# Solving the 8-row blocks of a delta head's inverse on VectorE instead of reaching them by products on TensorE

**Profiler page.** One profiled execution on the slowest core, in us unless ns is written; L12 is line 12 of the kernel. 1 busy time (PEld: TensorE's weight loads), 2 busy tenths in 40 slices (PEclk: granted clock), 3 DMA queues, 4 the chain that ended last, 5 costly groups with the idle time before them and its releaser, 6 DMA issues.

```text
span 4826.9 us, 66035 instructions
## 1 busy us (share of the span) xinstructions
PE 4642.5 (96%) x24602; PEld 4186.0 (87%) x24602; DVE 2780.6 (58%) x4289; ACT 1655.7 (34%) x2209; POOL 2414.5 (50%) x1220
## 2 busy tenths in 40 slices
PE   3899999999999999999989999999999999999998
PEld 2788887788888888878859999999999999999997
DVE  7343422555555554254555688777772666666664
ACT  2322221444444444222233333322323333333333
POOL 2333333322232222333434688877775767767663
PEclk7999999999999999999999999999999999999999
DMA  9487778878777666567645566599996888888883
GB/s 368 159 269 251 252 237 286 286 252 257 250 249 251 221 221 200 210 246 242 258 153 196 185 200 207 177 325 356 355 354 239 292 307 323 302 315 311 308 322 124
DMA packets 370464, 1244.73 MB, mean 258 GB/s; under 512 B 47712, under 2 KB 113376, under 8 KB 313088
## 3 DMA queue, kind: packets, MB, share of 16 engines
q1 hardware_dynamic: 242576, 834.77, 51.2%
q0 software_dynamic: 49152, 268.67, 14.8%
q10 hardware_dynamic: 78576, 139.36, 8.3%
HBM read 1039.48 MB, written 201.59 MB: 257 GB/s over the span
## 4 chain that ended last, share of the span: by engine, by line
PE 53%; issue 35%; POOL 8%; DMA 1%; DVE 1%; ACT 1%; POOLq 0%; ACTq 0%; SPq 0%; DVEq 0%
PE bank L1047 7%; PE bank L1051 7%; PE bank L1049 7%; PE bank L1134 7%; PE bank L1136 7%; PE bank L1135 7%; POOL lo L641 7%; PE bank L730 3%; PE bank L732 3%; PE bank L734 3%; POOL lo L651 1%; PE bank L744 1%; POOL G_d L689 1%; DMA half<-ada_late 0%; DMA cf<-act_d 0%
## 5 line engine op out<-in xcount | busy, mean ns | idle before, releaser
L641 POOL TENSOR_TENSOR lo<-raw,hi 128x2048 fp32r<-128x2048 f32 x168 | 772.4, 4598 | 1632.6 <-ACT hi L1193 1632.6
L651 POOL TENSOR_TENSOR lo<-raw,hi 128x1024 fp32r<-128x1024 f32 x376 | 905.0, 2415 | 453.2 <-ACT hi L1510 449.4
L730 PE MATMUL bank<-xh,hi 128*128 128x512 f32 x2336 | 980.1, 420 | 17.4 <-POOL lo L641 9.7
L734 PE MATMUL bank<-xh,lo 128*128 128x512 f32 x2336 | 918.0, 393 | 0.0
L732 PE MATMUL bank<-xl,hi 128*128 128x512 f32 x2336 | 915.6, 392 | 0.0
L1510 ACT ACTIVATE hi<-raw 128x1024 fp32r<-128x1024 f32 x528 | 546.9, 1057 | 928.2 <-PE bank L1051 764.8
L1047 PE MATMUL bank<-xh,hi 128*128 128x384 f32 (+1 forms) x2176 | 740.9, 341 | 18.1 <-DVE xl L1788 8.8
L1051 PE MATMUL bank<-xh,lo 128*128 128x384 f32 (+1 forms) x2176 | 737.0, 339 | 0.0
L1049 PE MATMUL bank<-xl,hi 128*128 128x384 f32 (+1 forms) x2176 | 736.8, 339 | 0.0
L1134 PE MATMUL bank<-CH,hi 128*128 128x384 f32 x2048 | 692.6, 338 | 4.7 <-POOL lo L651 3.8
L1136 PE MATMUL bank<-CH,lo 128*128 128x384 f32 x2048 | 686.9, 335 | 0.0
(11 more groups left out here) (319 smaller groups left out, 6499.7 us busy)
## 6 DMA issues: line engine op xcount, KB each, us to landing
raw<-stream SPq DMA_DIRECT2D x528, 512.0 KB, 5.9
raw<-stream SPq DMA_DIRECT2D x168, 1024.0 KB, 6.9
turn_in<-stream SPq DMA_DIRECT2D x256, 512.0 KB, 5.8
rows_d<-turn_out SPq DMA_DIRECT2D x512, 256.0 KB, 5.5
half<-ada_late SPq DMA_DIRECT2D x128, 512.0 KB, 4.6
arow<-stream SPq DMA_DIRECT2D x32, 1024.0 KB, 5.8
G_d<-dn_zero ACTq DMA_DIRECT2D x16, 1536.0 KB, 6.7
act_d<-etile ACTq DMA_DIRECT2D x128, 192.0 KB
```

Source lines behind the costliest of these rows:

```text
L641: nc.gpsimd.tensor_tensor(lo[s][:, :], raw[s][:, :], hi[s][:, :].bitcast(F32), ALU.subtract).then_inc(raw_used[s], 1)
L651: nc.gpsimd.tensor_tensor(lo_h[slot], raw_h[h % 4], hi_h[slot].bitcast(F32), ALU.subtract).then_inc(f_lo[h % 4], 1)
L730: nc.tensor.matmul(out, hi[slot][:, w], at_k(x[0], k), start=(k == 0), stop=False, skip_group_check=True)
L734: mm = nc.tensor.matmul(out, lo[slot][:, w], at_k(x[0], k), start=False, stop=(k == KT - 1), skip_group_check=True)
```

**Starting point.**

| What | Value |
|---|---|
| time, median of 3 | 4825.44 us (4824.29 to 4831.65) |
| span of the profiled execution | 4826.9 us |
| TensorE busy | 4642.5 us, 96% of the span |
| VectorE busy | 2780.6 us, 58% |
| ScalarE busy | 1655.7 us, 34% |
| GpSimd busy | 2414.5 us, 50% |
| chain that ended last | TensorE 53%, issue 35%, GpSimd 8% |
| mean transfer rate | 258 GB/s |

**Computes.**

```python
def gated_delta_rule(q, k, v, g, beta):
    ...
    gam = jnp.cumsum(gc, axis=-1)
    diff = gam[..., :, None] - gam[..., None, :]
    decay = jnp.where(i >= j, jnp.exp(jnp.where(i >= j, diff, 0.0)), 0.0)
    kb = kc * bc[..., None]
    lmat = jnp.where(i > j, jnp.einsum('nbhid,nbhjd->nbhij', kb, kc) * decay, 0.0)
    rhs = jnp.concatenate([vc * bc[..., None], kb * jnp.exp(gam)[..., None]], axis=-1)
    sol = lax.linalg.triangular_solve(lmat, rhs, left_side=True, lower=True, unit_diagonal=True)
    u, w = sol[..., :dv], sol[..., dv:]
    qk = jnp.einsum('nbhid,nbhjd->nbhij', qc, kc) * decay
    ...
    def step(state, inp):
        v_new = u_c - jnp.einsum('bhck,bhkv->bhcv', w_c, state)
        o = jnp.einsum('bhck,bhkv->bhcv', qd_c, state) + jnp.einsum('bhij,bhjv->bhiv', qk_c, v_new)
        state = state * cd_c[..., None, None] + jnp.einsum('bhck,bhcv->bhkv', kd_c, v_new)
        return state, o
```

**Modification.** The levels begin at 8-row blocks. VectorE computes these blocks by forward substitution, row by row, for all 64 blocks of a head at once (`solve_blocks`); TensorE then transposes the result and ScalarE copies it. Levels 0 and 1 are gone, and the four that are left take other steps. The exponentials and decay factors of a head (`decay_terms`, `decays`, `decay_factors`) move ahead to its own gate unit; the values' transposes wait for the beta factor, because its column of exponentials lies in the same bank. Keys' product comes before the queries'. The output of a head moves one unit later, and the turns are dealt out 3, 3, 2, 2 over the units instead of 2, 3, 3, 2 where a head has ten.

```diff
+SOLVED = 8
+FIRST_LEVEL = 2
+UPDATES = LEVELS - 1 - FIRST_LEVEL
+LEVEL_FIRST = (1, 11), (2, 0), (2, 6), (2, 11)
+LEVEL_SECOND = (1, 13), (2, 2), (2, 8), (2, 13)
...
-C_MANY = TURN_A + TURN_G + TURN_0
-C_FEW = C_MANY + MANY * MANY_HEADS
+MANY_PAIRS, FEW_PAIRS = 5, 2
+C_ONE = TURN_A + TURN_G + TURN_0
+C_MANY = C_ONE + FEW
+C_FEW = C_MANY + 2 * MANY * MANY_PAIRS
...
+        known = place("dn_known", [P, 4 * SOLVED, 32], F32, at_known)
+        masked = place("dn_masked", [P, 4, P // SOLVED + 1, SOLVED], F32, at_known + 4 * T * 4 - 4 * (P + SOLVED) * 4)
+        solved = bank[6][:, 0:P].rearrange("p (c n) -> p c n", c=4)
+        egc = bank[6][:, T - 4:T]
+        terms = place("dn_terms", [P, 4, 32 // SOLVED, SOLVED], F32, r1 + 3 * T * 4 + 512)
+        packed_l = place("dn_packed", [P, 4, SOLVED], F32, r1 + 3 * T * 4 + 1024)
+        one32 = place("dn_one32", [P, 32], F32, r1 + 3 * T * 4 + 1344)
+        minus = place("dn_minus", [P, P], F32, r1 + 3 * T * 4 + 1472)
+        inside = place("dn_inside", [P, P], F32, offset["acst"] + 4 * T * 4)
...
-            return range(*((0, 2), (2, 5), (5, 8), (8, 10))[j] if n == MANY else (2 * j, 2 * j + 2))
+            return range(*((0, 3), (3, 6), (6, 8), (8, 10))[j] if n == MANY else (2 * j, 2 * j + 2))
 
         def turns_between(n, j):
 
-            return ((0, 1, 2, 0) if n == MANY else (0, 0, 1, 0))[j]
+            return ((0, 1, 1, 0) if n == MANY else (0, 0, 1, 0))[j]
...
+                    if j == 1 and s is not None:
+                        sp.wait_ge(d_done, h - 1 + ONE)
+                        sp.dma_start(y_d[:, bass.ds(h - 2, 1), :].rearrange("p a t -> p (a t)"), yrow[s][:, :]
+                                     ).then_inc(s_kept, 16)
...
                 if j == 0 and k == 0:
                     pe.wait_ge(d_nrm, h * 2 + 2)
                     for c in range(4):
-                        mm = nc.tensor.matmul(bank4[3][:, c, :], cc(dk[p], c), cc(dq[p], c), start=True, stop=True,
+                        mm = nc.tensor.matmul(bank4[4][:, c, :], cc(dk[p], c), cc(dk[p], c), start=True, stop=True,
                                               skip_group_check=True)
                     mm.then_inc(d_p1, 1)
                     for c in range(4):
-                        mm = nc.tensor.matmul(bank4[4][:, c, :], cc(dk[p], c), cc(dk[p], c), start=True, stop=True,
+                        mm = nc.tensor.matmul(bank4[3][:, c, :], cc(dk[p], c), cc(dq[p], c), start=True, stop=True,
                                               skip_group_check=True)
                     mm.then_inc(d_p1, 1)
                     for c in range(4):
                         mm = nc.tensor.transpose(bank4[5][:, c, :], cc(dk[p], c), ident)
                     mm.then_inc(d_p1, 1)
                     pe.wait_ge(bank_free[0], h * 2 + (B_DN // 2 + 2))
+                    pe.wait_ge(d_bb, h * 2 + 1)
                     for c in range(4):
                         mm = nc.tensor.transpose(bank4[6][:, c, :], cc(dv[p], c), ident)
                     mm.then_inc(d_p1, 1)
-                if j == 0 and k == 12:
-                    pe.wait_ge(d_b0, h + 1)
+                if j == 1 and k == 6:
+                    pe.wait_ge(d_x, h * (UPDATES + 1) + 1)
+                    pe.wait_ge(d_kv, h + 1)
                     for c in range(4):
-                        mm = nc.tensor.transpose(bank4[3][:, c, :], cc(bt[0], c), ident)
-                    mm.then_inc(d_b0t, 1)
-                if j in (1, 2) and k in (0, 6, 11):
-                    lv = 3 * (j - 1) + (0, 6, 11).index(k)
-                    pe.wait_ge(d_x, h * LEVELS + lv + 1)
-                    pe.wait_ge(d_bt, h * (LEVELS - 1) + lv + 1)
+                        mm = nc.tensor.transpose(bank4[5][:, c, :], cc(XT, c), ident)
+                    mm.then_inc(d_xt, 1)
+                if (j, k) in LEVEL_FIRST:
+                    lv = FIRST_LEVEL + LEVEL_FIRST.index((j, k))
+                    if lv == FIRST_LEVEL:
+                        pe.wait_ge(d_xc, h + 1)
+                    pe.wait_ge(d_x, h * (UPDATES + 1) + lv - FIRST_LEVEL + 1)
+                    pe.wait_ge(d_bt, h * UPDATES + lv - FIRST_LEVEL + 1)
                     for c in range(4):
                         if lv < LEVELS - 2:
                             mm = nc.tensor.matmul(packed(bank[3], c, lv), cc(bt[(lv + 1) % 2], c),
@@ -943,12 +964,12 @@
                         else:
                             mm = nc.tensor.matmul(bank4[3][:, c, :], cc(bt[(lv + 1) % 2], c), cc(X, c), start=True,
                                                   stop=True, skip_group_check=True)
-                    if 0 < lv < LEVELS - 1:
+                    if lv > FIRST_LEVEL:
                         for c in range(4):
                             mm = nc.tensor.transpose(bank4[6][:, c, :], cc(X, c), ident)
                     mm.then_inc(d_t1, 1)
-                if j in (1, 2) and k in (2, 8, 13):
-                    lv = 3 * (j - 1) + (2, 8, 13).index(k)
+                if (j, k) in LEVEL_SECOND:
+                    lv = FIRST_LEVEL + LEVEL_SECOND.index((j, k))
...
-                if j < 2:
-                    copy_level(h, 3 * j)
+                if j == 1:
+                    copy_level(h, FIRST_LEVEL + 1)
                 if j == 2:
                     copy_values(h, 0)
 
+            def decays(h):
+
+                act.wait_ge(d_bc, (h + 1) * 32)
+                nc.scalar.activation(eg[:, :], BG[:, :], ACT.Exp).then_inc(d_eg, 1)
+                act.wait_ge(d_dd, h + 1)
+                nc.scalar.activation(dec[:, :], dec[:, :], ACT.Exp).then_inc(d_dec, 1)
+                act.wait_ge(d_kc, h + 1)
+                step(nc.scalar.activation(kcol[:, :], kcol[:, :], ACT.Exp))
+                nc.scalar.activation(egc, gcol[:, :], ACT.Exp).then_inc(d_egc, 1)
+                step.sync()
+
+            def copy_inverse(h):
+
+                act.wait_ge(d_xt, h + 1)
+                nc.scalar.activation(X[:, :], bank[5][:, :], ACT.Copy).then_inc(d_xc, 1)
...
+                    if j == 1 and not first:
+                        copy_inverse(h - 1)
                     if j in (1, 2):
                         root_qk(h, j - 1)
+                    if j == 1 and not first:
+                        copy_level(h - 1, FIRST_LEVEL)
 
                     if j == 0:
                         act.wait_ge(bank_free[1], h * 2 + B_DN // 2)
                     if not first:
                         ahead_of_unit(h - 1, j)
+                    if j == 3:
+                        decays(h)
...
-                if lv < LEVELS - 2:
+                if FIRST_LEVEL < lv < LEVELS - 2:
                     v.tensor_tensor(r4(bt[lv % 2]), bank4[4], level(lv + 2), ALU.mult).then_inc(d_bt, 1)
-                dve.wait_ge(d_xx, h * (LEVELS - 1) + lv + 1)
-                dve.wait_ge(d_x, h * LEVELS + lv + 1)
+                dve.wait_ge(d_xx, h * UPDATES + lv - FIRST_LEVEL + 1)
+                dve.wait_ge(d_x, h * (UPDATES + 1) + lv - FIRST_LEVEL + 1)
...
+            def decay_terms(h):
+
+                for x, n in ((bcol, 0), (gcol, 32)):
+                    step(v.tensor_copy(x[:, :], bycol[:, :, h + n] if isinstance(h, int) else
+                                       bycol[:, :, bass.ds(h + n, 1)].rearrange("p c a -> p (c a)")))
+                dve.wait_ge(d_bc, (h + 1) * 32)
+                step.sync()
+                for c in range(4):
+                    ins = v.scalar_tensor_tensor(cc(dec, c), cc(BG, c), gcol[:, c:c + 1],
+                                                 cst[:, C_NEG:C_NEG + P], ALU.subtract, ALU.add)
+                ins.then_inc(d_dd, 1)
+                v.tensor_tensor(kcol[:, :], BG[:, P - 1::P], gcol[:, :], ALU.subtract).then_inc(d_kc, 1)
+
+            def decay_factors(h):
+
+                dve.wait_ge(d_egc, h + 1)
+                v.scalar_tensor_tensor(nbeg[:, :], bcol[:, :], -1.0, egc, ALU.mult, ALU.mult).then_inc(d_bb, 1)
+                dve.wait_ge(d_dec, h + 1)
+                v.tensor_tensor(bt[0][:, :], dec[:, :], BB[:, :], ALU.mult).then_inc(d_bb, 1)
+
+            def solve_blocks(h):
+
+                dve.wait_ge(d_p1, h * 4 + 1)
+                dve.wait_ge(d_bb, h * 2 + 2)
+                step(v.tensor_tensor(bank[4][:, :], bank[4][:, :], bt[0][:, :], ALU.mult))
+                step.sync()
+                step(v.tensor_tensor(masked[:, :, 0:P // SOLVED, :].rearrange("p c g s -> p c (g s)"), bank4[4],
+                                     b4(minus[:, :]), ALU.mult))
+                dve.wait_ge(d_kv, h + 1)
+                step(v.tensor_copy(solved, one32[:, :].unsqueeze(1).to_broadcast([P, 4, 32])))
+                step.sync()
+                step(v.tensor_reduce(packed_l[:, :, :], masked[:, :, :, :].rearrange("p c g s -> p c s g"), AX.X, ALU.add))
+                step.sync()
+                step(v.transpose(known[:, :, :], packed_l[:, :, :].rearrange("p c s -> p (c s)").unsqueeze(2)
```

(157 more changed lines are left out.)

40 lines of the change are left out of this document (16 added, 24 removed).

**Outcome.** The kernel now needs 0.76% more time.

The changed kernel takes 4864.95 us (median of four, 4863.34 to 4866.56) against 4828.55 us of the kernel before in the runs beside it: 1.0076 times as long, 95% interval 1.0064 to 1.0088. Forecast were 4758 us. The span of the profiled execution is 4861.4 us.

What follows compares the result with a forecast made beforehand. TensorE was taken to bound the delta heads: 4.5 us saved a head, 72 us over 16 heads, less 5 us of waits, gave 4758 us, range 4738 to 4786 us.

Steps and rivals of the forecast that it cites:

- Each head needs 4.5 us less of TensorE: TensorE in the delta heads: removed products and transposes, less one added transpose, 4.2 us, plus 0.3 us of saved slow restarts.
- The blocks stand 12 us after the head's start and are asked for at 17 us: VectorE's solve: blocks ready some 12 us into the head, TensorE asking at step 6 of the second unit, about 17 us.
- The small operations of the solve: VectorE's solve: fourteen small operations at 0.2 to 0.3 us each, about 9 us in all with full-width operations and transpose.
- The sum: Delta heads: 4.5 us saved a head, 72 us over 16 heads, less 5 us in all for waits.
- Up to 1 us of waits a head, 0.3 us taken: TensorE in the delta heads: 0 to 1 us of waits allowed per head, 0.3 us taken, 5 us in all.
- the level-2 factor that was called the tightest: Step 11 of TensorE's second unit: VectorE reaches this factor within about 1 us of its due time.
- The chance of slower: VectorE's serial small operations take 0.7 us, blocks and level-2 factor come 5 to 6 us late: 4840 us; slower 0.04.

**Why the prediction was wrong.**

The main cause of the outcome is a wait of TensorE that the change brings into fourteen of sixteen heads. VectorE reaches the next head's query too late; TensorE waits 4.0 us for the squares of that query, which it has to sum for the norm, and then runs for 3 to 10 us at half its clock (granted 0.50 instead of 1.00). That is 8.5 us in a head with ten turns (71.6 us against 63.1 us) and more than eats the gain of 4.6 us. Over the fifteen periods between heads 69 us were gained and 110 us lost. VectorE is late because the solve starts late (in ten of the fourteen heads behind 3.9 us of waiting for ScalarE's copies), and because, being late, a multiplication of 12 elements a partition then falls under the 4.6 us operation by which GpSimd splits a weight tile, and takes up to 3.58 us (median 3.55 us) instead of 0.13 us. This long multiplication is called the hold-up below. With another kind of operation for the weights alone the kernel took 4823.46 us instead of 4864.95 us; with ScalarE's order alone changed, so that the solve starts earlier and the multiplication ahead of the split in most heads, 4812.81 us; with neither, but the two other losses mended (the turns, which are transposes of expert rows, dealt further apart, and VectorE's loop written out), 4867.44 us. With all of them mended it took 4760.23 us.

Point by point:

- *Each head needs 4.5 us less of TensorE, since levels 0 and 1 go and a transpose comes.* Right. The one period without a wait is 63.1 us against 67.7 us, and with all waits mended all are 63.0 to 63.3 us.
- *The blocks stand 12 us after the head's start and are asked for at 17 us.* They stand at about 15 us (in one head: start 1594.3 us, end of the solve 1609.4 us), still in time for the product that reads them. The small operations of the solve took 0.19 to 0.29 us, as estimated. The sum named ScalarE's copies but put no price on what stands ahead of them there, the output's root with its two table loads; VectorE waited 3.93 us for them. With the root behind the copies the blocks stand at 12.5 us, so the estimate of the work itself was good.
- *Up to 1 us of waits a head, 0.3 us taken.* This step failed: the wait is 4.0 us, and 8.5 us with the slower clock behind it. It looked at three consumers of VectorE's new work: the blocks, the level-2 factor, the values' transposes. It left out the work that the solve pushes back: the convolution of the next query, and behind it the norm's product at step 10 of the second unit, one step ahead of the level-2 factor that was called the tightest. The trace of the kernel before (rows below) shows this product due 25.4 us after the head's start, with the squares ready 5.1 us earlier. In the changed kernel, in the head that starts at 1594.3 us, TensorE asks for it at 21.0 us, 4.4 us earlier, because it has less to do before, and the convolution starts 4.8 us later, 19.8 us after the head's start instead of 15.0 us: 9.2 us against a margin of 5.1 us. Naming this consumer would not have been enough. With all losses mended VectorE waits 1.2 us for the copies, and the squares come 1.8 to 1.9 us early. The other 2.7 us of the wait for the copies and the 3.4 us of the hold-up, neither of which the sum had, make them late. The hold-up could not be read from the trace before, where the multiplication ended 2.8 us or more ahead of the next split.
- *The chance of slower, by small operations of 0.7 us each and 4840 us.* The size was near by luck, the way another: the small operations were short, and a wait costs more than its length through the clock.
- *The new deal of the turns and the longer loop.* The sum had no term for either. After the hold-up was mended, two more losses came to light: with the other operation and ScalarE's order together (4812.42 us) VectorE stood 7 to 11 us at each of four jumps back of its loop over the heads (30 us of the kernel's time came back when the loop was written out, 4782.30 us), and turns too close together waited 4 us for their rows (22 us, 4782.30 to 4760.23 us). In the changed kernel as it is they cost next to nothing, as the hold-up covers them: with the heads written out alone it took 4860.42 us, with the turns apart as well 4867.44 us. So the prediction's 4758 us is about the time of this change without its collisions, 4760.23 us with four further edits; on that chip the kernel before took 4832.18 us, 72 us more.

Three rows of the kernel before, in a head whose first product starts at 1560.96 us: the query's convolution, its squares, and the product that sums them:

```profile
1575.94 0.75 DVE L2040 TENSOR_SCALAR dn_cv<-bank,dn_cw 128x512 f32<-128x512 f32 x1
...
1580.61 0.63 ACT L1427 ACTIVATE dn_sq<-dn_q 128x512 f32<-128x512 f32 x1 [0.92 <-DVE dn_q L2052]
...
1586.38 1.02 PE L1001 MATMUL bank<-dn_sq,ones 128*128 128x512 f32 x2
```

On the hold-up: the Trainium skill, page "SBUF — State Buffer", section "Who interferes with whom", says that GpSimd and a VectorE operation in a two-port mode exclude each other for a whole instruction, with `tensor_scalar` among those that can and `tensor_reduce` on trn2 never. The traces agree: 3.55 us and an end 0.03 us after the split for the one, 0.12 us at the same place for the other. In which mode the multiplication ran no trace here shows.

On the jumps: the Trainium skill, page "Runtime: NRT & Kernel Launch", section "Instruction fetch mechanics", says that a taken branch whose target is no longer held has to fetch it first. The trace agrees: packets of instructions in the gap behind the jump in a pass of 291 records, none in one of 250, and no gap without the jump. Where between the two the limit lies was not tried, and the one jump back of the loop with eight turns a head (passes of 284 and 283 records) showed no such gap.

What stays open: how the gain of ScalarE's order and that of the other operation divide in the heads with ten turns, since each takes away most of the same wait (both together 4812.42 us). In the heads with eight turns, where no other loss interferes, the period was 68.6 us in the changed kernel, 64.2 to 64.4 us with the other operation alone, and 63.0 to 63.1 us with the order alone: there the order is enough. A one-time 3.0 us at the first head (the norm's product there waits 8.3 us instead of 5.3 us) was not pursued; the kernel before with the other operation for the weights waits 8.9 us there too, without VectorE's new setup for the solve.

**What to carry to other kernels.**

When work is added to an engine that has idle time, list not only who waits for the new work but who waits for everything behind it in that engine's order, with the due time of each; the nearest due time decides. Due times also move forward by the work that is taken out ahead of them (here from 25.4 to 21.0 us into the head). Look at what the delayed operations then run beside: an operation that ended 3 us ahead of another engine's long one may end up under it. Before such a loss is found, it can hide others: here two more came to light only when the first was gone. And count a wait of the matmul engine at more than its length when the clock falls behind it.

**What the runs showed of the hardware.**

- A VectorE multiplication of 12 elements a partition, SBUF to SBUF, took 3.55 us beside GpSimd's 4.6 us operation. It shows as a long duration, not as idle time, so no view of waits names it; that it ends with the other engine's operation gives it away. A reduction over one element, which copied the same twelve weights halved in advance, took 0.12 us during the split. Other VectorE operations that began during such splits kept their times (29 later steps of the convolution at 0.75 us, row steps at up to 0.29 us), but for one of 0.91 us instead of 0.68 us.
- After 4.0 us of waiting TensorE's granted clock was 0.50 for 3 to 10 us; after a wait of 0.75 us it stayed at 1.00. Between these the length alone did not decide: in the run with the other operation, ScalarE's order and the loop written out, the ten waits of 1.8 to 3.0 us brought 3.4 us at 0.50 in five heads and none in the other five (none behind one of 2.66 us, but behind one of 2.07 us).
- VectorE's loop with 291 records a pass stood 7 to 11 us at the jump back in the run with the other operation and ScalarE's order together, while the DMA engines were busy (share 0.98 to 0.99 in these stretches); the loop with 250 records did not stand there.
